# Keys and queries ahead of the attention loop, and all conditioning tiles on VectorE

**Profiler page.** One profiled execution on the slowest core, in us unless ns is written; L12 is line 12 of the kernel. 1 busy time (PEld: TensorE's weight loads), 2 busy tenths in 40 slices (PEclk: granted clock), 3 DMA queues, 4 the chain that ended last, 5 costly groups with the idle time before them and its releaser, 6 DMA issues.

```text
span 379.9 us, 6835 instructions; the slowest of 8 cores (375.1 to 379.9 us)
## 1 busy us (share of the span) xinstructions
PE 329.9 (87%) x2320; PEld 299.2 (79%) x2320; DVE 213.3 (56%) x400; ACT 126.3 (33%) x262; POOL 49.5 (13%) x29
## 2 busy tenths in 40 slices
PE   3799989789999959929797878799999999999991
PEld 0254979689989859818596877688999999999991
DVE  0164897954985994697897786935533540111012
ACT  1265713562401832744647531263000000000002
POOL 0000000000100060450928610000000000001110
PEclk9969996987999996977768799999999999999998
DMA  7999999833679628542333131996999999999701
GB/s 182 307 339 301 336 265 365 296 124 113 223 240 309 229 70 299 163 187 111 112 111 110 57 110 58 283 319 233 317 318 323 354 340 303 334 333 341 267 3 57
DMA packets 24705, 86.85 MB, mean 229 GB/s; under 512 B 2904, under 2 KB 3480, under 8 KB 24544
## 3 DMA queue, kind: packets, MB, share of 16 engines
q1 hardware_dynamic: 24672, 86.41, 69.1%
HBM read 85.70 MB, written 0.70 MB: 227 GB/s over the span
## 4 chain that ended last, share of the span: by engine, by line
PE 52%; DVE 16%; issue 15%; DMA 6%; ACT 6%; SPq 3%; DVEq 1%; ACTq 0%
PE PS L550 26%; PE PS L863 10%; DMA RAW<-w_ada 6%; PE PS L761 4%; DVE JUNK L1157 3%; PE PS L726 2%; DVE MT L1414 2%; DVE EARLY_JUNK L1157 1%; PE PS L747 1%; DVE RC L1438 1%; ACT XA L1103 1%; PE PS L579 1%; SPq L492 1%; ACT SS L1073 1%; ACT PROD L899 1%
## 5 line engine op out<-in xcount | busy, mean ns | idle before, releaser
L550 PE MATMUL PS<-H,RAW 128*128 128x132 f32 x640 | 72.7, 276 | 0.5 <-ACT H L1120 0.3
L550 PEld LDWEIGHTS PS<-H,RAW 128*128 128x128 f32 x640 | 72.2, 190 | 1.0 <-issue 1.0
L1157 DVE SCALAR_TENSOR_TENSOR JUNK<-RAW,COND 128x1024 f32<-128x1024 f32 x48 | 69.7, 1453 | 3.1 <-DVE MOD L1172 0.2
L1541 POOL TENSOR_TENSOR PROD<-RAW,COND 128x1024 f32<-128x1024 f32 x16 | 42.6, 2678 | 77.7 <-ACT PROD L899 43.8
L863 PE MATMUL PS<-AB,RAW 128*128 128x132 f32 x352 | 40.6, 276 | 0.0
L863 PEld LDWEIGHTS PS<-AB,RAW 128*128 128x128 f32 x352 | 40.1, 190 | 0.0
L550 PE MATMUL PS<-HO,RAW 128*128 128x134 f32 (+1 forms) x288 | 37.2, 290 | 1.1 <-DVE MIX L1359 0.6
L550 PEld LDWEIGHTS PS<-HO,RAW 128*128 128x128 f32 x288 | 36.2, 202 | 1.6 <-issue 1.6
L1515 DVE TENSOR_TENSOR AB<-PS,SL 128x132 f32<-128x132 f32 x20 | 5.9, 295 | 44.8 <-PE PS L550 44.8
L1126 ACT ACTIVATE SL<-PS 128x132 f32<-128x132 f32 x20 | 5.6, 281 | 63.6 <-PE PS L550 63.6
L528 PE MATMUL PS<-RAW,CS 128*2 128x512 f32 x32 | 18.8, 742 | 7.8 <-DMA RAW<-w_ada 7.8
(11 more groups left out here) (162 smaller groups left out, 484.4 us busy)
## 6 DMA issues: line engine op xcount, KB each, us to landing
RAW<-w_ada SPq DMA_DIRECT2D x48, 512.0 KB, 8.1
RAW<-w_gu SPq DMA_DIRECT2D x44, 512.0 KB, 11.3
RAW<-w_down SPq DMA_DIRECT2D x22, 512.0 KB, 14.2
RAW<-w_in SPq DMA_DIRECT2D x18, 512.0 KB, 5.4
XK<-x_slots SPq DMA_DIRECT2D x8, 512.0 KB, 21.6
RAW<-w_out SPq DMA_DIRECT2D x8, 512.0 KB, 3.7
RAW<-w_uq SPq DMA_DIRECT2D x8, 384.0 KB, 6.5
RAWK<-w_in SPq DMA_DIRECT2D x3, 512.0 KB, 13.9
```

The costliest lines, as they stand in the source:

```text
L550: mm = pe.matmul(dst, RAW[raw_of(s)][:, k * P:(k + 1) * P], t, start=k == 0, stop=k == len(tokens) - 1)
L1157: dve.scalar_tensor_tensor(junk_of(n)[:], RAW[g % NRAW][:], 1.0, COND[:, st, :], ALU.mult, ALU.mult, accum_out=MOD[:, tile_of(n), st:st + ...
L1541: pool.tensor_tensor(PROD[st][:], RAW[g % NRAW][:], COND[:, st, :], ALU.mult).then_inc(ada_product, 1)
```

**Old kernel.**

| what | value |
|---|---|
| median of 3 runs | 383.18 us |
| the profiled execution: its time, its span | 381.89 us, 379.9 us (cores 375.1 to 379.9) |
| PE, DVE, ACT, POOL busy | 329.9, 213.3, 126.3, 49.5 us |
| granted clock, cores | 0.924 to 0.946 of full speed |
| DMA | 86.85 MB, 229 GB/s over the span |
| conditioning, VectorE late (L1157, JUNK) | 48 halves, 69.7 us |
| conditioning, VectorE early (L1157, EARLY_JUNK) | 16 halves, 19.5 us |
| conditioning products on GpSimd (L1541) | 16 halves, 42.6 us |
| their sums on ScalarE (L899), 140 to 250 us | 16 halves, 16.7 us |
| scores (L726), values (L761) | 21.9, 20.1 us of PE busy |
| division, its reciprocal (L1438) | 8, 980 ns each |

**Task.**

```python
mod = silu(c) @ w_ada + b_ada                  # conditioning: 1024 -> 6 * 1024, two streams
sh1, sc1, g1, sh2, sc2, g2 = split(mod, 6)
h = rms_norm(x) * (1 + sc1) + sh1
c_q, c_kv, k_r, u, g_b, g_c = split(h @ w_in)  # 768, 256, 32, 3 * 512
q = rms_norm(c_q, q_norm_g) @ w_uq             # 8 heads of 64 + 32 (rotated)
kv = concat(past_latent, rms_norm(c_kv)) @ w_ukv   # 8 heads: keys 64, values 64
p = softmax(mask(q_nope @ k_nope + q_rope @ k_rope) * scale)
mix = concat(p @ v, g_b * conv(g_c * u)) @ w_out
x = x + g1 * mix
h = rms_norm(x) * (1 + sc2) + sh2
x = x + g2 * ((silu(h @ w_gate) * (h @ w_up)) @ w_down)
y = rms_norm(x, final_norm_g)
```

**Modification.** Keys of all four pairs of heads and all eight queries are made ahead of the loop (`KT` holds eight heads); two heads' queries share a bank, a copy and a rotation. All 40 conditioning tiles are on VectorE: 8 early, 3 beside the panels, 6 beside the values, 4 beside the queries, one per head in two halves for seven heads, 4 and 8 as before. The junk output goes to `PROD[0]`. The loop over heads has another order on TensorE, ScalarE and VectorE. The query gain is applied in ScalarE's copy, so the query norm is one instruction. The order of the first loads, and the places of the latent sums among the panels, shift a little.

```diff
-ADA_FIRST, ADA_PANELS, ADA_VALUES, ADA_OUT, ADA_LAST = KD, 2, 5, 4, KD
-ADA_HEAD = (1, 2, 3, 4, 6)
+ADA_FIRST, ADA_PANELS, ADA_VALUES, ADA_UQ, ADA_HEADS, ADA_OUT, ADA_LAST = KD, 3, 6, 4, HEADS - 1, 4, KD
...
+POOLED = ()
...
-    order = [("gain", n) for n in range(KD - 1)] + [("ada", next(ada)), ("gain", KD - 1)]
+    order = [("gain", n) for n in range(HALF_KD + 1)] + [("ada", next(ada))] + [("gain", n) for n in range(HALF_KD + 1, KD)]
...
-    order += [("uk", 0), ("ada", next(ada))]
+    order += [("uk", 0)] + [("ada", next(ada)) for _ in range(ADA_VALUES)]
     for h in range(N_UQ):
-        if h < ADA_VALUES - 1:
+        order.append(("w", S_UQ + h))
+        if h % 2 and h // 2 < ADA_UQ // 2:
             order.append(("ada", next(ada)))
-        order.append(("w", S_UQ + h))
-    order += [("ada", next(ada)) for _ in range(HEADS + len(ADA_HEAD))]
+    order += [("ada", next(ada)) for _ in range(ADA_UQ // 2 + ADA_HEADS)]
...
-        KT = at("KT", [P, 4, NS], F32, xk0)
+        KT = at("KT", [P, HEADS, NS], F32, xk0)
...
@@ TensorE
-                if n == 2:
+                if n == 3:
                     latent_sums()
-                if n == 3:
+                if n == 4:
                     own_sums()
-                if n == 4:
+                if n == 5:
                     spread_latents()
...
-            keys(0, 0)
-            keys(0, 1)
-            pe.wait_ge(cq_normed, KQ)
-            for h in range(HEADS - UQ_LATE):
-                query(h)
-
+            for p in range(NPAIR):
+                if p == NPAIR // 2:
+                    pe.wait_ge(cq_normed, 1)
+                    for h in range(HEADS):
+                        query(h)
+                keys(p, 0)
+                keys(p, 1)
+
+            scores(0, range(KT_TILES))
             for h in range(HEADS):
-                scores(h, range(6))
+                last = h == HEADS - 1
+                if last:
+                    pe.wait_ge(k_kept, 4 * NPAIR)
+                    output(0, 0)
+                else:
+                    scores(h + 1, range(4))
+                turn_maxima(h)
+                if last:
+                    output(1, 0)
+                else:
+                    scores(h + 1, range(4, KT_TILES))
+                spread_maxima(h)
                 if h:
-                    spread_maxima(h - 1)
-                scores(h, range(6, KT_TILES))
-                if h >= 2:
-                    mix_values(h - 2)
...
-                turn_maxima(h)
-            mix_values(HEADS - 2)
-            spread_maxima(HEADS - 1)
+                    mix_values(h - 1)
@@ ScalarE
-                    act.activation(CQ[:, n, :], PS[:, in_bank(n), 0:W], ACT.Copy)
+                    act.activation(CQ[:, n, :], PS[:, in_bank(n), 0:W], ACT.Copy, scale=vec(V_QG + n))
...
+            for p in range(NPAIR // 2):
+                for n in range(2):
+                    keep_keys(p, n)
+            key_rows(6)
+            key_rows(7)
+            for p in range(NPAIR):
+                keep_query(p)
+            for p in range(NPAIR // 2, NPAIR):
+                for n in range(2):
+                    keep_keys(p, n)
+            keep_scores(0)
+            key_rows(4)
+            key_rows(5)
             for h in range(HEADS):
-                keep_scores(h)
-                if h < 2:
-                    for i in range(2):
-                        keep_query(4 + 2 * h + i)
-                if h >= 1:
-                    exponentials(h - 1)
-                if h // 2 + 1 < NPAIR:
-                    keep_keys(h // 2 + 1, h % 2)
-                add_ada()
-            exponentials(HEADS - 1)
+                if h + 1 < HEADS:
+                    keep_scores(h + 1)
+                exponentials(h)
@@ VectorE
             sum_squares(0)
+            half_ada()
             sum_squares(1)
...
             rotate_keys(1)
+            half_ada()
...
-            for i in range(KQ):
-                dve.scalar_tensor_tensor(CN[:, i, :], CQ[:, i, :], vec(V_QG + i), RQ[:], ALU.mult, ALU.mult).then_inc(cq_normed, 1)
+            dve.tensor_tensor(CN[:], CQ[:], RQ[:].unsqueeze(1).broadcast_to([P, KQ, W]), ALU.mult).then_inc(cq_normed, 1)
...
-            for h in range(HEADS - UQ_LATE):
-                rotate_query(h)
+            for p in range(NPAIR):
+                rotate_queries(p)
+                if p < ADA_UQ // 2:
+                    ada()
+            for _ in range(ADA_UQ // 2):
+                ada()
...
-            for h in range(HEADS + 1):
-                if h:
-                    shift(h - 1)
-                if h < HEADS:
-                    maxima(h)
-                    if h < 2:
-                        for i in range(UQ_LATE // 2):
-                            rotate_query(HEADS - UQ_LATE + UQ_LATE // 2 * h + i)
+            maxima(0)
+            for h in range(HEADS):
+                top_maxima(h)
+                if h < ADA_HEADS:
+                    half_ada()
+                shift(h)
+                if h + 1 < HEADS:
+                    maxima(h + 1)
                 if h >= 2:
                     divide(h - 2)
-                if h < HEADS:
-                    if h in ADA_HEAD:
-                        half_ada()
-                    top_maxima(h)
-                    if h in ADA_HEAD:
-                        half_ada()
+                if h < ADA_HEADS:
+                    half_ada()
+            divide(HEADS - 2)
             divide(HEADS - 1)
@@ GpSimd
-            for i, n in enumerate(POOLED):
-                g = PLACE[("ada", n)]
-                loaded(pool, g)
-                for st in range(2):
-                    if i:
-                        pool.wait_ge(ada_added, 2 * i - 1 + st)
-                    pool.tensor_tensor(PROD[st][:], RAW[g % NRAW][:], COND[:, st, :], ALU.mult).then_inc(ada_product, 1)
```

More of the change, by code:

```diff
@@ L75 @@
 N_ADA = 5 * KD
-FROM_HEADS = ADA_FIRST + ADA_PANELS + ADA_VALUES
+FROM_HEADS = ADA_FIRST + ADA_PANELS + ADA_VALUES + ADA_UQ
 HALF_KD = KD // 2
@@ L95 @@
 NRAW = 12
[L98 to L103, removed]
-        if h in ADA_HEAD:
[L105 to L111, removed]
+POOLED = ()
+assert FROM_HEADS + ADA_HEADS + ADA_OUT + ADA_LAST == N_ADA
 def load_order():
     ada = iter(range(N_ADA))
-    order = [("gain", n) for n in range(KD - 1)] + [("ada", next(ada)), ("gain", KD - 1)]
+    order = [("gain", n) for n in range(HALF_KD + 1)] + [("ada", next(ada))] + [("gain", n) for n in range(HALF_KD + 1, KD)]
     order += [("ada", next(ada)) for _ in range(ADA_FIRST - 1)]
@@ L142 @@
 WEIGHTS_AFTER = {("gain", 3): (0,), ("gain", 4): (1, 2)}
-SLOTS_AFTER = {("gain", 3): (0,), ("gain", 4): (1,), ("gain", 6): (2,), ("gain", 7): (3,), ("ada", 1): (4, 5), ("ada", 2): (6, 7)}
+SLOTS_AFTER = {("gain", 3): (0,), ("gain", 4): (1, 2), ("gain", 7): (3,), ("ada", 1): (4, 5), ("ada", 2): (6, 7)}
 def after_gate(i):
@@ L153 @@
 TILES = 3
-UQ_BANKS, UQ_LATE = (2, 7), 4
+UQ_BANKS = (2, 7)
 VALUE_BANKS = (2, 7)
@@ L452, in junk_of @@
         def junk_of(n):
-            return EARLY_JUNK if n < ADA_FIRST else JUNK
+            return EARLY_JUNK if n < ADA_FIRST else PROD[0]
         def in_bank(n):
@@ L496, in _ @@
                     sp.dma_start(RAWK[i][:], d_in[i]).then_inc(kvw_loaded[i], 16)
-                if (kind, n) == ("gain", 6):
-                    sp.dma_start(COND[:], d_cond[None].broadcast_to([P, 2, D])).then_inc(cond_loaded, 16)
                 for k in SLOTS_AFTER.get((kind, n), ()):
+                    if k == 2:
+                        sp.dma_start(COND[:], d_cond[None].broadcast_to([P, 2, D])).then_inc(cond_loaded, 16)
                     sp.dma_start(XK[:, k], d_x[:, k]).then_inc(x_loaded[k], 16)
@@ L565, in _, with kv_product @@
             turn_group(0)
-            def kv_product(k):
+            def kv_product(k, halves=(0, 1)):
                 c = slice(k * P, (k + 1) * P)
                 pe.wait_ge(x_lo, k + 2 if k else 1)
-                order = [(h, i) for i in range(N_KV) for h in range(2)] if k == 0 else [(h, i) for h in range(2) for i in range(N_KV)]
+                order = [(h, i) for i in range(N_KV) for h in halves] if k == 0 else [(h, i) for h in halves for i in range(N_KV)]
                 for h, i in order:
@@ L583, in kv_product @@
                         mm.then_inc(kv_full, 1)
-                if k < KD - 1:
+                if k < KD - 1 and 1 in halves:
                     mm.then_inc(kv_step, 1)
@@ L588, in _ @@
             for k in range(KD):
[L589 to L592, removed]
+                if k == HALF_KD - 1:
+                    for n in range(HALF_KD + 1, KD):
+                        first_gain(n)
+                    kv_product(k, (0,))
                     turn_group(1)
+                    kv_product(k, (1,))
+                else:
+                    kv_product(k)
                 if k == KD - 3:
@@ L691, in query @@
             def query(h):
[L693 to L696, removed]
+                p = h // 2
```

(111 more changed lines are left out.)

**After the run.** New time over old: 0.961, so faster.

The changed kernel took 367.55 us (median of 4 runs, 367.27 to 367.86), the kernel before 382.61 us beside it: a ratio of 0.961, 95% interval 0.959 to 0.964, so 14.8 us less by the ratio. The prediction was 377.5 us, with 371 to 384 as its range.

What follows compares the result with a forecast made beforehand. The prediction took the eight-head loop across TensorE, ScalarE and VectorE as the bound. Starting near 160 us, seven 8.2 us turns end at 217.5 instead of 221.8; with about 1 us from merging, 5 us gained: 377.5 us, range 371 to 384.

Steps and rivals of the forecast that it cites:

- VectorE waits behind GpSimd: In the head loop, GpSimd's conditioning products lengthen VectorE's half tile from 1.23 to 1.93 us, second maximum from 0.44 to 1.42.
- the length of a turn: One head's turn of the loop was to take 8.2 us after the change, where it took 10.5 us.
- some waits stay: In each loop turn, remaining waits were allowed for when taking 8.2 us over VectorE's about 7.6 us, which included gaps.
- the merged operations: Merged normalisation and rotations were to save about 1 us.
- near 7: TensorE's scores and values in a loop turn: 3.8 us at full clock, near 7 at the granted clock of 0.74.
- ScalarE's sums: In the head loop, 1.2 us a head of sums ahead of the key and score copies would go.
- The keys: Taking the key products out of the head loop was to remove about 1.4 us a head.
- The late start: Queries and keys made ahead of head 0 start its maxima near 160 us, ten later than before.
- The way to the other side: Less dense TensorE falls to half clock in the loop; turns stay 10.5 us, giving 392 us; slower by over 2% 0.09.
- the gain would pass whole into the end: After the loop, the unchanged feed-forward stage, TensorE bound at full granted clock, was to move forward whole.

**Why the prediction was wrong.**

The main cause of the gain is that GpSimd no longer multiplies conditioning tiles beside VectorE. While one of its 16 products ran (2.7 us on average), a VectorE operation with two SBUF inputs that met it waited for its end: in the trace before the change VectorE lost 19.5 us that way. With the products cut to 32 of 1024 columns and nothing else changed, the kernel before fell by 25.5 us by core (377.7 to 352.2 us; by core is the median span over the cores with a mean granted clock of 0.91 or more, here and below). With all tiles moved to VectorE and the loop left as it was, it took 365.0 us; with the whole change, 363.0. With the conditioning part alone undone, the changed kernel took 380.9 us, beside 378.6 for the kernel before. With 16 such products added to the changed kernel, which nothing waited for, it took 389.5 us.

Point by point:

- That VectorE waits behind GpSimd was seen rightly, and so were the undisturbed lengths: 1.23 us for a half tile and 0.44 us for the second maximum were read from the trace, 1.22 and 0.43 were measured. But it was called "part of" the cost and never summed. The sum over the trace of before was there to be made: 11.2 us in the halves, 5.9 in the second maxima, 2.4 elsewhere, 19.5 in all. Of the 25.5 us that went with the products, the other 6 weren't parted by a run. A part of them lies ahead of the loop, where TensorE had waited 4.0 us for a rotation that came late and had a granted clock of 0.66 around that wait (from 140 to 150 us; 1.00 with the products cut): the loop started 8.5 us earlier there, for some 4 us less of waiting on VectorE.
- The step that failed is the length of a turn, forecast at 8.2 us: about 7.6 us of VectorE's own work, and the rest because "some waits stay". Measured were 6.5 us on average and 7.0 in the last four turns; the first turns have no division, and hardly a wait stayed on VectorE (18.9 of 20 us busy from 180 to 200 us). Seven turns at 8.2 instead of 6.5 are 11.8 us, and the time was missed by 10: the loop also started 3 us less late than forecast, and 4.0 us were lost behind it. What the merged operations brought, put at 1 us, wasn't measured apart.
- Two readings under that step don't hold, though neither is a term of the 8.2 us. TensorE's 3.8 us of scores and values at full clock make 5.1 us at the granted 0.74, not "near 7", so TensorE had more room in the turn than was thought (measured after the change: 38.6 us of them over eight heads, 4.8 us each). And ScalarE's sums were put at 1.2 us a head, where each head had two of 1.04 us with a read-out of 0.19 us, 2.5 us together. Without these sums the kernel before was 3.9 us faster, while VectorE waited more (23.3 us, where it had been 19.5).
- The keys were given as the first thing that makes a turn shorter. With the keys of two pairs put back into the loop the kernel took 363.1 us against 363.0, with turns of 6.5 us in both. VectorE held the turn (18.7 of 20 us busy with the keys there, from 180 to 200 us), and TensorE had the room.
- The late start was nearly right: ten microseconds were forecast, 7.1 measured. The old order with all tiles on VectorE starts its loop 5.1 us earlier, which is about what keys and queries ahead cost, needs 7.6 us a turn and ends its last division within 0.5 us of the new one. So keys, order and merged operations together brought the 2.0 us between 365.0 and 363.0.
- The way to the other side, a clock that falls because TensorE is less dense without the keys, went the other way: the granted clock from 180 to 200 us rose from 0.74 to 0.91, and with half of the keys put back it was 0.89. From 150 to 220 us TensorE's waits for VectorE had become shorter, the longest 2.7 us where it had been 5.8. With GpSimd products added beside the changed loop the clock fell to 0.50 and 0.67 in the two windows from 160 to 200 us, with waits of up to 7.3 us on TensorE, and VectorE was busy for 18.3 and 19.5 of 20 us: the clock followed the turn there and didn't set it. No run held the clock fixed, so what its rise brought isn't known. The Trainium skill has TensorE's clock gated by how busy the engine was ("TensorE: Matmul & The Clock Gate", section "What's actually happening"). The two windows beside the added products agree with it; what made the clock rise to 0.91 no run here shows.
- That the gain would pass whole into the end held nearly: of 18.4 us at the last maxima, 16.1 were left at the last division and 14.4 in the span. 1.0 us of the first 2.3 went because head 7's top maxima now stand behind a division and a half tile (205.0 to 207.5 us), where they stood behind a division alone; the other 1.3 weren't parted. Of the 1.7 us behind the last division 1.2 went to a wait of TensorE for a gate panel's load, which wasn't there before.

Taken together, taking GpSimd's products away freed 25.5 us, and doing the 8 tiles on VectorE instead cost 16 halves of 1.22 us, 20 us of VectorE's time, of which 12.8 us reached the end (352.2 to 365.0, with ScalarE's sums gone as well in the second).

**What to carry to other kernels.**

Before work is given to GpSimd, look at what VectorE runs beside it: if GpSimd reads SBUF, each VectorE operation with two SBUF inputs may wait out a whole GpSimd instruction, and a short one on the chain pays as much as a long one. In a trace this doesn't show as idle time but as one operation with a maximum far above its minimum; sum (mean - minimum) x count over VectorE's lines, and take that sum into the forecast: here it was 19.5 us, and 25.5 us went with the products. When one engine is busy for 90% of a loop's turn, add up its own work for the turn and put nothing on top without a wait that the trace shows.

**What the runs showed of the hardware that was not expected.**

A GpSimd that runs instructions back to back doesn't keep VectorE out for good. Beside 16 products in 45.7 us, three maxima in a row took 1.69, 2.39 and 2.25 us (undisturbed 0.70, 0.43 and 0.30), 1.0 to 2.0 us too long each, and the half tile right behind them its usual 1.21 us. Operations that read at most one operand from SBUF kept their lengths to within 10 ns in the same stretch (the shift 1247 ns against 1246 in the changed kernel, the reciprocal of a PSUM tile 985 against 980 ns).
